# First two heads' scores copied straight to the search, and the tokens' rows loaded by one repeating transfer a part

### Which function is being tuned?

```python
xn = rms_norm(x, g_mix)
q, k, v, c, gt = split(xn @ w_in)
h = x + (sigmoid(ga) * attention(q, k, v) + sigmoid(gc) * conv(c)) @ w_out
x2 = rms_norm(h, g_ffn)                                  # a token's row, 1024 numbers
q = (x2 @ w_pq).reshape(T, 8, 2, 128)
s = einsum('thpd,hpkd->thpk', q, sub_keys)               # scores: 8 heads, 2 x 128 keys
ts, ti = top_k(s, 16)
cand = ts[:, :, 0, :, None] + ts[:, :, 1, None, :]       # 256 candidates
best, j = top_k(cand, 16)                                # 16 experts a token and head
idx = (ti[0] * 128 + ti[1]) at j
w = softmax(best) * gelu(einsum('thkd,td->thk', expert_u[idx], x2))
y = h + einsum('thk,thkd->td', w, expert_v[idx])
```

### What does the change do?

Two things. `DIRECT` goes from 0 to 2: for the first two heads of tile 0, ScalarE copies the scores from PSUM into the search's buffer (and also, as before, to the buffer that is stored to DRAM); their search doesn't wait for a store and a load, and `walk` places these searches, and what follows them, by the shorter times. And `xs` of a part is read by one transfer whose source is repeated four times, not by four; the four parts of tile 0 are asked for at the end of `rows` of group 0, not just ahead of the first gather.

```diff
-DIRECT = 0
+DIRECT = 2
...
+    sc_direct = sem("sc_direct")
...
                 last.then_inc(x2T_done, 1)
                 stored[0] += 1
+            if g == 0:
+                reload(4)
...
         def scores_out(g, h):
...
+            if n < DIRECT:
+                nc.scalar.activation(sc[n].rearrange("p m k -> p (m k)"), aux(a)[:, 0:256], ACT.Copy).then_inc(sc_direct, 1)
+                act.wait_ge(sc_direct, n + 1)
             nc.scalar.activation(sc_out[h % 2][:, 0:NT[g] * 256], aux(a)[:, 0:NT[g] * 256], ACT.Copy).then_inc(sc_ready, 1)
...
         def search(n, piece):
             tile, h = divmod(n, PH)
-            if piece == 0:
+            if piece == 0 and n >= DIRECT:
...
         def reload(pieces):
...
                 act.wait_ge(hx_stored[tile], 32)
...
-                for a in range(4):
-                    act.dma_start(xs[32 * a:32 * a + 32, j, :], hx[tile * P + 32 * j:tile * P + 32 * j + 32, D:2 * D]).then_inc(xs_in[j], 16)
+                rows_of = hx[tile * P + 32 * j:tile * P + 32 * j + 32, D:2 * D]
+                act.dma_start(xs[:, j, :], rows_of[None, :, :].to_broadcast([4, 32, D])).then_inc(xs_in[j], 16)
...
         def search(n, piece):
             s = sc[n % 2]
             if piece == 1:
-                dve.wait_ge(sc_landed[n % 2], 16 * (n // 2 + 1))
+                if n < DIRECT:
+                    dve.wait_ge(sc_direct, n + 1)
+                else:
+                    dve.wait_ge(sc_landed[n % 2], 16 * (n // 2))
...
             if q < 4:
-                dve.wait_ge(xs_in[j], 64 * (tile + 1))
+                dve.wait_ge(xs_in[j], 16 * (tile + 1))
```

### Where does the old version spend its time?

How to read it: one execution, slowest core, us unless ns; L and a number is a source line. 1 busy time by engine, 2 the same in 40 slices (tenths; PEclk the granted TensorE clock), 3 DMA queues, 4 the chain that set the end, 5 groups by cost and what they waited for, 6 DMA issues and landing times.

```text
span 2608.6 us, 29977 instructions
## 1 busy us (share of the span) xinstructions
PE 1781.6 (68%) x10772; PEld 1219.8 (47%) x10772; DVE 1458.6 (56%) x4013; ACT 686.6 (26%) x1584; POOL 718.6 (28%) x649
## 2 busy tenths in 40 slices
PE   8999769989799788996777777785323333233333
PEld 8889647766477575774554555553000000000000
DVE  1551154477643225546767645556756777577764
ACT  2551122466432112335653311111100110001000
POOL 0000112222222002222223322334434444344441
PEclk9989879999899899998988888897556666666665
DMA  8537879975689668996657999999999999999996
GB/s 283 200 114 252 309 273 395 362 293 210 267 339 395 273 239 317 406 363 263 236 218 296 405 369 420 421 421 421 421 364 421 421 421 420 373 420 421 421 420 252
DMA packets 134851, 882.75 MB, mean 338 GB/s; under 512 B 16688, under 2 KB 23216, under 8 KB 32304
## 3 DMA queue, kind: packets, MB, share of 16 engines
q0 software_dynamic: 92880, 673.75, 64.4%
q1 hardware_dynamic: 24448, 171.37, 17.4%
q10 hardware_dynamic: 17376, 35.72, 4.0%
HBM read 860.80 MB, written 19.98 MB: 338 GB/s over the span
## 4 chain that ended last, share of the span: by engine, by line
PE 46%; DMA 36%; issue 7%; DVE 5%; POOL 3%; ACT 2%; ACTq 1%; SPq 0%; DVEq 0%; POOLq 0%
PE psum L641 20%; DMA uv<-in_exp_uv,idx 16%; DMA kT<-in_exp_uv,idx 10%; PE psum L937 8%; PE psum L917 8%; DMA v<-in_exp_uv,idx 5%; PE psum L655 3%; DMA w<-in_exp_uv,idx 2%; POOL uv L615 2%; DMA xs<-hx 1%; PE psum L777 1%; PE psum L795 1%; DVE uv L1586 1%; POOL v L615 1%; PE psum L692 1%
## 5 line engine op out<-in xcount | busy, mean ns | idle before, releaser
L615 POOL DMA_INDIRECT uv<-in_exp_uv,idx x474 | 522.2, 1102 | 1609.4 <-PE psum L917 1073.3
L1586 DVE CUSTOM_DVE_ANT_0 uv<-uv,xs 128x1024 f32<-128x1024 f32 x474 | 575.6, 1222 | 452.4 <-DMA uv<-in_exp_uv,idx 402.9
L917 PE MATMUL psum<-uv,wst 128*32 128x512 f32 x1896 | 444.7, 801 | 375.8 <-DVE wst L1563 344.7
L641 PE MATMUL psum<-xn,w 128*128 128x256 f32 (+1 forms) x3072 | 587.7, 351 | 7.9 <-DVE xn L1297 5.1
L641 PEld LDWEIGHTS psum<-xn,w 128*128 128x128 f32 x3072 | 512.8, 195 | 89.7 <-issue 33.7
L917 PEld LDWEIGHTS psum<-uv,wst 128*32 128x32 f32 x1896 | 78.2, 132 | 570.4 <-DVE wst L1563 405.5
L1235 ACT ACTIVATE small<-small 128x4 f32<-128x4 f32 x160 | 32.9, 205 | 981.8 <-DVE small L1586 981.0
L917 PE MATMUL psum<-v,wst 128*32 128x512 f32 x220 | 127.1, 947 | 76.2 <-DVE wst L1563 76.2
L917 PE MATMUL psum<-kT,wst 128*32 128x512 f32 x224 | 118.2, 939 | 70.5 <-DVE wst L1563 53.2
L917 PE MATMUL psum<-w,wst 128*32 128x512 f32 x220 | 103.0, 1040 | 79.7 <-DVE wst L1563 79.7
L960 ACT ACT_TABLE_LOAD x114 | 146.3, 1283 | 3.9 <-issue 1.8
(11 more groups left out here) (178 smaller groups left out, 2414.5 us busy)
## 6 DMA issues: line engine op xcount, KB each, us to landing
w<-in_wts SPq DMA_DIRECT2D x144, 1024.0 KB, 8.8
xs<-hx ACTq DMA_DIRECT2D x80, 128.0 KB, 13.7
w<-in_caches SPq DMA_DIRECT2D x8, 1024.0 KB, 4.9
uv<-in_exp_uv,idx POOLq DMA_INDIRECT x474, 19.0
srch<-scs ACTq DMA_DIRECT2D x40, 128.0 KB
scs<-work ACTq DMA_DIRECT2D x16, 256.0 KB, 7.5
u<-in_keys SPq DMA_DIRECT2D x3, 1024.0 KB, 5.8
hx<-y ACTq DMA_DIRECT2D x5, 512.0 KB, 6.8
```

The costliest lines, as they stand in the source:

```text
L615: nc.gpsimd.indirect_dma_start(out=uv[SLOT[m]], out_offset=None, in_=exp_uv, in_offset=bass.IndirectOffsetOnAxis(ap=idx[k % IDX_RING][:, 4 ...
L641: last = nc.tensor.matmul(bank(n)[:, part * T:(part + 1) * T], wslot[position(n) % W_RING][:, k, part * P:(part + 1) * P], rows_of[:, k, : ...
L917: last = nc.tensor.matmul(psum[32 * j:32 * j + 32, s, :], wst[k % 2][:, j, :], uv[SLOT[item_of(4 * k + j)]][:, D + s * 512:D + (s + 1) * 512],
L1586: nc.vector.tensor_tensor_reduce(row, row, xs[:, j, :], 1.0, 0.0, ALU.mult, ALU.add, a_dot[k % 2][:, j:j + 1]).then_inc(dots, 1)
```

### How fast was the old version?

| | us |
|---|---|
| median of 3 runs | 2608.4 (2603.7 to 2609.9) |
| the profiled execution's own time | 2611.0 |
| its span | 2608.6 |
| PE / DVE / ACT / POOL busy | 1781.6 / 1458.6 / 686.6 / 718.6 |
| bytes moved | 882.75 MB, mean 338 GB/s |
| xs<-hx transfers | 80 of 128 KB, 13.7 from issue to landing (median) |
| issue of one such transfer on ACT's queue | 0.44 |
| DVE's waits for xs<-hx from 1450 us on | 18.8 in 5 waits |

### Did it help?

Run time went up by 5.1%.

The changed kernel took 2739.72 us (median of 4 runs, 2736.16 to 2741.81) against 2608.1 us before: ratio 1.0506, 95% interval 1.0488 to 1.0524. It is 132 us slower. The profiled execution took 2738.25 us, its span 2735.8 us.

A forecast was written before the change was run, and what follows sets the result against it. It took the front as bound by a chain of DMA waits between PE stretches, the end by gathers on 99% busy DMA engines. Terms -14 -6 +4 -1 = -17 us gave 2591 us, 8 times in 10 between 2576 and 2608.

The forecast's parts named there:

- the transfers of later tiles carry the same bytes: Later tiles' xs loads: one transfer for four saves little, as DVE waits for xs only 18.8 us late; 0 to -3 us.
- The strongest way to be slower: Four later tile boundaries: repeating transfer on fewer DMA engines lands some 10 us later each; +25 net, 2633 us; slower 0.12.
- the early load has tile 0's rows landed by 300 us: Rows step of group 0: xs issued near 280 us lands before the first gather, removing DVE's 14.14 us wait; -14 us.
- The total of -17 us: Whole kernel: -14 -6 +4 -1 = -17 us, carried through to the DMA-bound end, giving 2591 us.
- The early steps: Front, around 286 to 365 us: rows' early load -14, direct copy -6, ScalarE's wait and issues +4 us.
- ScalarE's wait for the store of x2 and four issues in the rows step: Rows step: ScalarE waits and issues four transfers before emptying the first query block, for which PE waits; +4 us.
- the direct copy lets the first gather go out near 297 us: Tile 0's first search starts near 287, not 299.6; first gather near 297, not 309.7; -6 us.

### Why was the prediction wrong?

The main cause of the 132 us is the one transfer a part, not the direct copy, the early load or the new order. This transfer, whose source is `[4, 32, 1024]` with four outermost, kept about four of the sixteen DMA engines busy: with only it and the rest of some gathers under way, the DMA share was 0.24 and 4.07 packets of both were under way in the mean, and more than four of its own 4 KB packets were for under 0.1% of the time in which tile 3's rows were loaded. Both slow down: xs got 34 GB/s, and the uv gathers issued from 1978 to 2053 us landed after 50.1 us (median of 4), those at the same boundary of the kernel before (1907 to 1950 us) after 37.5, those of a full stretch (2100 to 2300 us) after 26.3. For each of the four parts of tile 3's rows VectorE then waits 12 to 19 us, and for 49 us there no slot comes free and no gather is issued; this comes back at four later tiles, at 26 to 30 us each (115 us), with 12 us more before the first of them. Put alone into the kernel before, the transfer gave 2729.5 us. With a source of 4 x 32 distinct rows, nothing read twice, the kernel took 2738.5 us; with 8 x 16 rows 2651.9; with 16 x 8 rows 2592.9; back to four transfers of 32 rows, 2603.8. The same bytes in packets of the same size ride in all of them. The share of 0.24 and the order of the times with 4, 8 and 16 outermost agree with the theory. It remains the author's estimate that a transfer gets as many engines as its source has outermost: the packet records don't name the engine of a packet.

The steps of the prediction:

- It said that the transfers of later tiles carry the same bytes, so that one for four saves little: 0 to -3 us. This is the step that failed, and it alone turned the sign: it measured +26 to +30 us a tile, and with four transfers a part again the kernel was 0.2% faster than before. It weighed bytes and left out how many of them are under way at once. The old form, 32 rows outermost, showed no such loss; joining four such transfers into one with four outermost brought it.
- The strongest way to be slower named just this mechanism, fewer engines at the four later boundaries, but with 10 us each and a total of 2633 us (its own terms, 40 less 17, give 2631), and slower had a chance of 0.12. The mechanism fits what was measured (a share of 0.24), its size was off by a factor of nearly three, and the chance far too low. What was left out is that the gathers' packets are held up as well: of the 4.07 packets under way from 2042 to 2046 us a part were theirs, and between 1978 and 2053 us only 235 GB/s moved, which is 33 us of lost transfer time in one boundary against 9 us before. The harm was also not kept to the later tiles: at tile 0's load the store of the scores was held up behind these transfers, and ScalarE waited 30.2 us for it up to 349.5 us.
- It said that the early load has tile 0's rows landed by 300 us and takes their wait out of the chain: -14 us. In the changed kernel a dot still waited 10.1 us for them at 346 us. The rows did come early in the kernel with 16 x 8 rows, and the wait moved: its chain has 35.5 us for the first gathers (uv) from 306.8 us, and group 1's first matmuls began at 355.5 us, 27 us later than the 328.7 before. The early gathers and search pieces stand in every engine's order ahead of group 1, and the front waits with them.
- The total of -17 us did come out once the new transfer had 16 x 8 rows: that kernel took 2592.9 us against 2610.0 before. But it did so by luck, as the parts were others. The early steps should have shown by 360 us; yet the same matmuls of group 1 (L692 before, L693 there) still ran 4.8 us late near 510 us. Later ones (L839 and L840) ran 8.2 us ahead at 711 us, and tile 1's rows were asked for 12.9 us sooner. So the gain arose after 510 us, most of it while group 1's attention ran beside tile 0's gathers. Which wait gave it is not shown.
- It put ScalarE's wait for the store of x2 and four issues in the rows step at +4 us. That was too much for transfers that go out quickly: with 16 x 8 rows the four issues took 2.6 us, and the first query block's copy came at 285.3 us, only 0.5 us later than before (284.7). In the changed kernel it came 1.7 us later. But in the kernel with four separate transfers for each part 16 issues took 9.9 us, the copy came at 296.3 us, and the gain over before was 6 us and not 17. With the early load alone put in by four transfers a part, the gain was none (ratio 1.0009).
- It said that the direct copy lets the first gather go out near 297 us, 12 us sooner. In the changed kernel the first search did start at 288.0 us, but the gather went out at 307.3: the issue of the scores' store took 16.5 us behind the four transfers on ScalarE's queue. With 16 x 8 rows the gather went out at 296.7.

These rows of the chain of waits of the kernel with 16 x 8 rows (start us, us, what) show the wait for the first gathers and the late start of group 1:

```profile
306.79 35.49 DMA uv<-in_exp_uv,idx
...
355.48 6.70 PE psum L680 x16
```

These are the matmuls named above, between 360 and 960 us, in the kernel before and in the one with 16 x 8 rows, whose lines stand one further down (line, engine, instruction, count: ns of one, first and last start us):

```profile
L692 PE MATMUL psum<-sq,consts x16: 592/592/697, 448.5 to 510.1; 128*128 128x512 f32 x16
L693 PE MATMUL psum<-sq,consts x16: 592/592/697, 453.4 to 514.9; 128*128 128x512 f32 x16
...
L839 PE MATMUL psum<-sq,consts x16: 379/634/766, 719.2 to 725.3; 128*128 128x256 f32 x16
L840 PE MATMUL psum<-sq,consts x16: 379/379/483, 711.0 to 715.6; 128*128 128x256 f32 x16
```

### What carries over to other kernels?

Before transfers are joined, look at the outermost dimension of the source as the instruction will carry it: a repeat of four put in front made a transfer here that left the DMA share at 0.24 beside the rest of some gathers, and the kernel took 2739.7 us, against 2592.9 with 16 outermost. The stalls fell on the gathers too: 235 GB/s moved at a boundary, where 421 do in full stretches. (Where one transfer loads a part, only the source was varied; the destination had 128 partitions outermost each time.) Several transfers with 32 rows outermost cost issue time instead (16 of them 9.9 us of ScalarE's queue), so the place of the issues counts when something waits behind them. A DMA share near a simple fraction of one (0.24 here) in a stretch where little but one transfer is left is a sign to look for. Its absence did not clear the run with 8 x 16 rows: where half of the 16 engines would give 0.5, the share from 1960 to 1980 us was 1.02, with gathers under way beside it.

### What did the runs show of the hardware?

- The issue of what came behind these transfers took longer as well. On ScalarE's queue, the store of the scores behind such transfers took 16.50 us to issue near 288 us and 17.66 us near 981 us, where 0.33 us is usual (0.34 at the same place with 16 x 8 rows), and the fourth issue for tile 3's rows took 9.38 us in place of 0.55. The second store landed after 46 us in the chain, where before a wait of the same kind took 17.4 us. The row of the chain of the changed kernel:

```profile
981.60 45.96 DMA scs<-work
```

- The loss against an outermost dimension of 16 (2592.9 us) was 59 us with 8 (2651.9) and 146 us with 4 (2738.5). The kernel before, taken again beside the run with 8, took 3.7 us longer than beside the other two. With 8, DVE and PE stall in the boundary too, but the DMA engines as a whole stay busy: share 1.02 from 1960 to 1980 us, though at only 274 GB/s where full slices have 421. In these 20 us a gather's 8 KB packet is recorded at 481 ns in the mean, where in full stretches it takes 314: the share counts packets that take longer. What makes them longer is not shown. The stretch of the kernel with 8 x 16 rows (columns: PE, PEld, DVE, ACT, POOL busy, PEclk, DMA share, GB/s):

```profile
1960.00:1980.00 20.00, 0.00 (x0) 0.00 (x0) 3.20 (x11) 0.00 (x0) 0.00 (x0) 0.50 1.02 274
```
